# Bringing the forget gate's sum into the max scores on VectorE instead of by one-hot matmuls

## Chip, cores and metric

The kernel runs on all 8 cores of one Trainium2 chip. Each core computes 64 of the 512 tokens and everything that these need of the tokens before them; the cores exchange nothing. The metric is the device time of the slowest core, in microseconds.

## What is computed

A two-layer decoder: forgetting attention and an MLP, then sliding-window attention and an MLP. The change touches only the first attention. Cut to it:

```python
log_f = jax.nn.log_sigmoid(proj[..., 3 * hw:] + b_f)        # per token and head
c = jnp.cumsum(log_f, axis=1).transpose(0, 2, 1)            # (heads, tokens)
s = jnp.einsum('bqhd,bkhd->bhqk', q[:, t0:t1], k[:, :t1]) * scale
s = s + c[:, :, t0:t1, None] - c[:, :, None, :t1]
s = jnp.where(mask, s, -jnp.inf)
p = jax.nn.softmax(s, axis=-1)
o = jnp.einsum('bhqk,bkhd->bqhd', p, v[:, :t1])
```

The softmax subtracts each query's largest score, so c of the query falls out, and minus c of the key stays. There are 16 heads of 64 channels and 512 keys.

## The kernel before

Projections run in three passes on a high and a low part of each number (fp32r), so each weight tile (1 MB, 128 x 2048) is loaded by SP's queue, copied to its high part by ScalarE (L539, `high(t)`), and its low part is made in two halves by VectorE (L812) and GpSimd (L463), `low(t)`. The queue loads tiles in order, each load waiting until its slot's last tile is done with (`load(t)`).

The first attention works on pairs of heads, `i` = 0 to 7. TensorE makes keys (`keys`) and queries (`queries`) of a pair two or three pairs ahead. VectorE scales them (`qk_raw`, `qk_refine`, `qk_norm`: c_raw, c_sq, c_y, c_n), and ScalarE copies the normed ones (`qk_high`: k_hl L618, q_hh L623 and L624). Scores are then made twice:

- `max_scores(i)` on TensorE: queries on the partitions, keys along the row, one bank of 384 or 512 keys for each of two query blocks and two heads, from the high parts alone. A bank is a matmul of the scores (L1296), a matmul with a one-hot row of the identity that adds row 2i + e of `negc_r`, minus the gate's sum, to all partitions (L1297), and a mask (L1298).
- `maxima(i)` on VectorE reduces each bank to minus its largest score (L942, L943; second head first). `max_diag` on ScalarE puts these on a diagonal (L609, L610).
- `scores(i)` on TensorE: keys on the partitions, all three terms, the diagonal through ones, the mask (L1312 to L1317). `exps` on ScalarE (L641) adds minus the gate's sum there by the activation's bias, from `negc_t`. `outputs` and `dens` (L1327, L1335) and on VectorE `probs_sum` (p_sum), `q_low` (q_ll L934) and `outs` (a reciprocal L959, and o_f L963) finish a pair.

Every engine's order is written out by hand. VectorE's for pair i is: outs(i-1), qk_refine(i+1), qk_norm(i+1), maxima(i), qk_raw(i+2), o_low(i-1), low(i+7), sq_low(i+2), probs_sum(i), q_low(i+1). ScalarE's is: qk_rstd_steps(i+1), high(i+7), key copies(i+1), diagonal of pair i's second head, query copies(i+1), the other diagonal, o_high(i-1), exps(i, 0), qk_square(i+2), exps(i, 1). TensorE's is: max_scores(i) with queries(i+2) around its last bank, scores(i), half of keys(i+3), head_sums(i+2), outputs(i), dens(i), the rest of keys(i+3); for pairs 5 to 7, values and projections stand in place of the keys and queries that are no more.

The gate's sum is made once before the pairs: VectorE scans it into `g_c` (16 rows of 512, L987), subtracts it (fourth step of `gate_vstep`), copies it to `negc_r` (L993), and TensorE turns `g_c` into `negc_t` (L1397). low(3) comes behind that copy in VectorE's order.

Of the kernel before, what the change touches and what calls it, by code (L numbers as in the profile page):

```python
# [23 lines left out]
ALU = mybir.AluOpType  # L24
ACT = mybir.ActivationFunctionType
F32 = mybir.dt.float32
# [4 lines left out]
P = 128  # L31
# [3 lines left out]
HEADS = 16  # L35
# [128 lines left out]
def build(nc, x, tiles, w_gate, gains_in, b_f, sinks_in, rel_bias, consts, pad, pad_window, out):  # L164
    with ExitStack() as ctx:
# [24 lines left out]
        def sem(name):  # L190
            return ctx.enter_context(nc.semaphore(name))
# [23 lines left out]
        masks_r = sb("masks_r", [P, MASKS], F32R)  # L215
        negc_r = sb("negc_r", [P, T], F32R)
        negc_t = sb("negc_t", [P, TB, HEADS])
# [20 lines left out]
        raw = [at(f"raw{s}", [P, TILE], F32, off) for s, off in enumerate(slot_off)]  # L238
        split_off = [ring_off + 8 * TILE * s for s in range(RING)] + [area + 8 * TILE * s for s in range(2)]

        raw_first = raw[0][:].rearrange("p (k n) -> p k n", k=KC)
# [64 lines left out]
        ps = ctx.enter_context(nc.psum_tensor("ps", [P, 8 * 512], F32))  # L306
        ext = nc.dram_tensor("ext", [HEADS, HOTS], F32, kind="Internal").ap()

        def two_banks(b, c, n):
# [14 lines left out]
        def bank(b, c=0, n=512):  # L324
# [20 lines left out]
                             "x_refined", "x_r_ready", "x_turned", "v_r_ready"))  # L345
        wg_hi_ready, wg_lo_ready, gate_turned, gate_step, gate_vstep, negc_ready, negc_turned, negc_t_ready = (
            sem(n) for n in ("wg_hi_ready", "wg_lo_ready", "gate_turned", "gate_step", "gate_vstep", "negc_ready",
                             "negc_turned", "negc_t_ready"))
# [50 lines left out]
        def _(sp):  # L399
# [8 lines left out]
            def load(t):  # L408
                s = raw_slot(t)
                before = tile_before(t)  # L410
                if before is None and s == GATE_SLOT:

                    sp.wait_ge(o_lo_ready, PAIRS)
                elif before is None and s == INPUT_SLOT:

                    sp.wait_ge(tile_used, KV0 + 1)
                elif before is None and BASE_SLOTS + LATE_SLOTS <= s < INPUT_SLOT:

                    sp.wait_ge(tile_used, SPLIT_TILES[RING_ORDER[(s - BASE_SLOTS - LATE_SLOTS) // 2]][-1] + 1)
                elif before is None and BASE_SLOTS <= s < INPUT_SLOT:  # L420

                    sp.wait_ge(o_lo_ready, PAIRS)
                elif before is not None and before < N_SPLIT:

                    sp.wait_ge(lo_dve, before + 1)
                    sp.wait_ge(lo_pool, before + 1)
                elif before is not None:

                    sp.wait_ge(tile_used, before + 1)
                sp.dma_start(raw[s][:], tiles[t]).then_inc(landed[s], 16)  # L430

            for t in range(N_TILES):
                if t:
                    load(t)
                if t == 1:
                    sp.dma_start(kept[:], consts[:, 0:C_KEPT]).then_inc(consts_landed, 16)
# [369 lines left out]
        def _(dve):  # L806
# [16 lines left out]
            V.memset(warm_up[:], 0.0).then_inc(cleared, 1)  # L823
            dve.wait_ge(cleared, 1)
            V.tensor_copy(negc_r[:], warm_up[:, 0:T]).then_inc(cleared, 1)
            def fold(squares, added):
# [110 lines left out]
            def maxima(i):  # L937

                for n, e in enumerate(HEAD_ORDER):
                    dve.wait_ge(max_scored, 2 * i + n + 1)  # L940
                    b = 4 + 2 * e
                    V.tensor_reduce(neg_max[:, i % 2, e, 0:1], bank(b, 0, 3 * P), AX_X, ALU.max, negate=True)  # L942
                    V.tensor_reduce(neg_max[:, i % 2, e, 1:2], bank(b + 1), AX_X, ALU.max, negate=True).then_inc(max_found, 1)  # L943

# [45 lines left out]
            V.tensor_tensor(g_c[:], pad_sb[:], g_c[:], ALU.subtract).then_inc(gate_vstep, 1)  # L990
            dve.wait_ge(gate_vstep, 4)
            dve.wait_ge(cleared, 2)
            V.tensor_copy(negc_r[0:HEADS, :], g_c[:]).then_inc(negc_ready, 1)  # L993
            low(3)
# [223 lines left out]
        def _(pe):  # L1218
# [61 lines left out]
            def max_scores(i, blocks=MAX_BLOCKS):  # L1280
# [7 lines left out]
                for e, n in blocks:  # L1288
                    hd = 2 * i + e
                    pick = ident_r[:, hd:hd + 1].to_broadcast([P, P])  # L1290
                    if i and e == 0 and n == 0:

                        pe.wait_ge(o_ready, i)
                    keys_n = 3 * P if n == 0 else T
                    dst = bank(4 + 2 * e + n, 0, keys_n)
                    mm(dst, q_hh[:, i % 2, e, OWN * n:OWN * n + P], k_hl[:, i % 2, e, 0:keys_n], start=True, stop=False)  # L1296
                    mm(dst, pick, negc_r[:, 0:keys_n], start=False, stop=False)  # L1297
                    ins = mm(bank(4 + 2 * e + n, keys_n - P, P), ident_r[:], mask_n[n], start=False, stop=True)  # L1298
                    if n == e:

                        ins.then_inc(max_scored, 1)
# [92 lines left out]
            pe.wait_ge(v_r_ready, 1)  # L1394
            pe.wait_ge(negc_ready, 1)
            for kb in range(TB):
# [348 lines left out]
```

## Time and profile before

| | us |
|---|---|
| median of 2 timed runs | 481.69 (478.50 and 484.89) |
| the profiled execution | 478.97 |
| its span, slowest core (core 3) | 477.2 |
| spans of the eight cores | 464.1 to 477.2 |

Every number of the trace below is of that one profiled execution and of core 3. The first attention's pairs run from about 77 to 207 us of the span. "Busy" of TensorE includes modelled ends of matmuls that overlap, so the start of one instruction to the start of the next says more than its duration.

### The profile page before, as it was taken

Reading aid. Unit: us, or ns where it says so; the run is one execution under the profiler, and the core shown is the slowest. Engines: PE = TensorE matmul, PEld = TensorE weight load, DVE = VectorE, ACT = ScalarE, POOL = GpSimd, SP = SyncE. Lnnn points to the kernel's source line nnn. Section 1 sums busy time; section 2 is a strip of 40 time slices with the busy share of each in tenths; the row PEclk is TensorE's granted clock in tenths of the full one; section 3 lists DMA queues with packets and bytes.
Section 4 is the critical chain, followed back from the end, with each engine's and each line's share of the span. In section 5 each row is a group of like instructions: output and inputs, shape, how many; then the busy total and the mean of one; then the engine's idle time right before and its main releaser. Section 6 shows DMA issues by size and latency. Waiting matters only on the chain.

```text
span 477.2 us, 7263 instructions; the slowest of 8 cores (464.1 to 477.2 us)
## 1 busy us (share of the span) xinstructions
PE 462.8 (97%) x2910; PEld 385.2 (81%) x2910; DVE 287.6 (60%) x427; ACT 235.9 (49%) x403; POOL 169.3 (35%) x97
## 2 busy tenths in 40 slices
PE   5799999999999999999999999999999999999997
PEld 4779999889888999999999999999999575333332
DVE  2778846889999978699886545555572254211100
ACT  2854557787778755655866556453541134110000
POOL 0222333033303313113897887768683300000000
PEclk8699999999999999998888888999999999988999
DMA  7993630233122012279976645667987999999970
GB/s 139 353 327 130 191 128 36 88 96 70 78 91 88 19 72 90 88 229 325 336 255 214 229 178 180 220 224 247 317 310 259 310 319 352 341 350 349 345 286 22
DMA packets 17105, 98.78 MB, mean 207 GB/s; under 512 B 2064, under 2 KB 4512, under 8 KB 5808
## 3 DMA queue, kind: packets, MB, share of 16 engines
q1 hardware_dynamic: 17040, 98.31, 61.5%
q8 instruction: 23, 0.38, 0.3%
q14 instruction: 10, 0.08, 0.1%
q10 hardware_dynamic: 32, 0.02, 0.0%
HBM read 98.04 MB, written 0.28 MB: 206 GB/s over the span
## 4 chain that ended last, share of the span: by engine, by line
PE 72%; DVE 14%; ACT 8%; DMA 2%; issue 2%; SPq 0%; DVEq 0%
PE ps L1340 24%; PE ps L1525 15%; PE ps L1341 10%; ACT p_t L641 3%; PE ps L1245 3%; PE ps L1246 2%; PE ps L1247 2%; DMA raw<-tiles 2%; DVE w_lo L812 2%; PE ps L1597 2%; DVE den L959 1%; ACT k_hl L618 1%; PE ps L1229 1%; DVE q_ll L934 1%; PE ps L1230 1%
## 5 line engine op out<-in xcount | busy, mean ns | idle before, releaser
L463 POOL TENSOR_TENSOR w_lo<-raw,w_hi 128x768 fp32r<-128x768 f32 (+2 forms) x47 | 118.2, 2517 | 86.3 <-ACT w_hi L539 85.8
L539 ACT ACTIVATE w_hi<-raw 128x2048 fp32r<-128x2048 f32 x47 | 89.5, 1910 | 36.7 <-PE ps L1341 31.7
L812 DVE TENSOR_TENSOR w_lo<-raw,w_hi 128x1280 fp32r<-128x1280 f32 (+2 forms) x47 | 82.7, 1761 | 32.2 <-ACT w_hi L539 32.2
L1340 PE MATMUL ps<-xg_hl,w_hi 128*128 128x384 f32 x256 | 84.2, 400 | 0.7 <-DVE w_lo L812 0.6
L1340 PE MATMUL ps<-r_hl,w_hi 128*128 128x384 f32 x256 | 73.6, 362 | 0.0
L1341 PE MATMUL ps<-xg_hl,w_lo 128*128 128x192 f32 x256 | 68.3, 267 | 0.0
L1341 PE MATMUL ps<-r_hl,w_lo 128*128 128x192 f32 x256 | 64.4, 251 | 0.0
L1341 PEld LDWEIGHTS ps<-xg_hl,w_lo 128*128 128x128 f32 x256 | 56.5, 221 | 0.0
L1340 PEld LDWEIGHTS ps<-xg_hl,w_hi 128*128 128x128 f32 x256 | 55.1, 215 | 1.6 <-DVE w_lo L812 1.2
L483 POOL TENSOR_TENSOR k_hl<-c_n,k_hl 64x512 fp32r<-64x512 f32 x16 | 20.6, 1288 | 86.9 <-ACT k_hl L618 85.3
L1341 PEld LDWEIGHTS ps<-r_hl,w_lo 128*128 128x128 f32 x256 | 49.4, 193 | 0.0
L1340 PEld LDWEIGHTS ps<-r_hl,w_hi 128*128 128x128 f32 x256 | 48.5, 190 | 0.0
L1525 PE MATMUL ps<-raw,xg_b 128*64 128x512 f32 x128 | 33.5, 681 | 0.0
L1525 PE MATMUL ps<-raw,r_b 128*64 128x512 f32 x128 | 29.1, 614 | 0.0
L1245 PE MATMUL ps<-w_hi,xn_hl 128*128 128x256 f32 x96 | 27.7, 288 | 0.0
L1246 PE MATMUL ps<-w_hi,xn_hl 128*128 128x256 f32 x96 | 27.1, 283 | 0.0
L1247 PE MATMUL ps<-w_lo,xn_hl 128*128 128x256 f32 x96 | 27.1, 283 | 0.0
L1229 PE MATMUL ps<-xn_hl,w_hi 128*128 128x512 f32 x64 | 26.1, 408 | 0.2 <-DVE w_lo L812 0.2
L1525 PEld LDWEIGHTS ps<-raw,xg_b 128*64 128x64 f32 x128 | 9.8, 152 | 19.6 <-issue 19.4
L1230 PE MATMUL ps<-xn_hl,w_hi 128*128 128x512 f32 x64 | 25.0, 391 | 0.0
L1231 PE MATMUL ps<-xn_hl,w_lo 128*128 128x512 f32 x64 | 25.0, 391 | 0.0
L1525 PEld LDWEIGHTS ps<-raw,r_b 128*64 128x64 f32 x128 | 9.3, 141 | 18.4 <-issue 18.4
(248 smaller groups left out, 952.5 us busy)
## 6 DMA issues: line engine op xcount, KB each, us to landing
raw<-tiles SPq DMA_DIRECT2D x88, 1024.0 KB, 9.5
x_in<-x SPq DMA_DIRECT2D x2, 512.0 KB, 10.7
x_in<-x SPq DMA_DIRECT2D x1, 768.0 KB, 11.9
h<-x SPq DMA_DIRECT2D x1, 768.0 KB, 19.5
hk<-ext SPq DMA_DIRECT2D x2, 384.0 KB, 8.9
raw<-tiles SPq DMA_DIRECT2D x2, 256.0 KB, 11.4
ctemp<-consts SPq DMA_DIRECT2D x1, 480.0 KB, 9.8
raw<-tiles SPq DMA_DIRECT2D x1, 384.0 KB, 12.4
```

Of the source, the lines that this page charges most:

```text
L463: G.tensor_tensor(w_lo[split_slot(t)][:, c], raw[raw_slot(t)][:, c], w_hi[split_slot(t)][:, c].bitcast(F32), ALU.subtract).then_inc(lo_poo ...
L539: A(w_hi[split_slot(t)][:], raw[raw_slot(t)][:], ACT.Copy).then_inc(w_hi_ready, 1)
L812: V.tensor_tensor(w_lo[split_slot(t)][:, c], raw[raw_slot(t)][:, c], w_hi[split_slot(t)][:, c].bitcast(F32), ALU.subtract).then_inc(lo_dve, 1)
L1229: mm(dst, st_hi, mv_hi, start=start, stop=False)
L1230: mm(dst, st_hi, mv_lo, start=False, stop=False)
L1231: return mm(dst, st_lo, mv_hi, start=False, stop=stop)
L1245: mm(dst, xn_hi[:, k, tok], wh[:, k, :], start=k == 0, stop=False)
L1246: mm(dst, xn_lo[:, k, tok], wh[:, k, :], start=False, stop=False)
L1247: ins = mm(dst, xn_hi[:, k, tok], wl[:, k, :], start=False, stop=k == KC - 1)
L1340: mm(dst, st_hi, mv, start=start, stop=False)
L1341: return mm(dst[:, 0:W], st_lo, mv[:, 0:W], start=False, stop=stop)
L1525: ins = mm(ps[OWN * half:OWN * half + OWN, 512 * dst_bank:512 * dst_bank + 512], st, w[:, 512 * half:512 * half + 512], start=start, stop= ...
```

## The change

The four one-hot matmuls of a pair go, with `negc_r` and the two copies that filled it. Instead SP's queue writes `g_c` to memory once (`c_rows`), and for each pair a DMA whose source repeats with step 0 brings its two rows to all 128 partitions (`bias`, 512 KB, two buffers in the space of a weight slot that is still free then). `maxima` becomes one custom VectorE instruction per bank: score plus bias, times -1, written back over the scores, and the minimum kept. TensorE's turning of `g_c` waits for `g_c` itself.

```diff
+        bias, = stack(slot_off[FREE_SLOT], ("bias", [P, 2, 2, T], F32))
+        c_rows = nc.dram_tensor("c_rows", [HEADS, T], F32, kind="Internal").ap()
...
-                if before is None and s == GATE_SLOT:
+                if before is None and s in (GATE_SLOT, FREE_SLOT):
 
                     sp.wait_ge(o_lo_ready, PAIRS)
...
+            def bias_load(i):
+
+                src = bass.AP(c_rows.tensor, 2 * i * T, [[0, P], [1, 2 * T]])
+                if i >= 2:
+                    sp.wait_ge(max_found, 2 * i - 2)
+                if i:
+                    sp.wait_ge(bias_landed, 16 * i)
+                sp.dma_start(bias[:, i % 2].rearrange("p e n -> p (e n)"), src).then_inc(bias_landed, 16)
+
             for t in range(N_TILES):
                 if t:
                     load(t)
+                if t == AHEAD:
+                    sp.wait_ge(bias_row_stored, 16)
+                    sp.wait_ge(gate_vstep, 4)
+                    sp.dma_start(c_rows, g_c[:]).then_inc(bias_row_stored, 16)
+                    sp.wait_ge(bias_row_stored, 2 * 16)
+                    bias_load(0)
+                    bias_load(1)
+                if 0 <= t - AHEAD - BASE_SLOTS < PAIRS - 2:
+                    bias_load(t - AHEAD - BASE_SLOTS + 2)
...
-            dve.wait_ge(cleared, 1)
-            V.tensor_copy(negc_r[:], warm_up[:, 0:T]).then_inc(cleared, 1)
...
             def maxima(i):
 
+                dve.wait_ge(bias_landed, 16 * (i + 1))
                 for n, e in enumerate(HEAD_ORDER):
                     dve.wait_ge(max_scored, 2 * i + n + 1)
-                    b = 4 + 2 * e
-                    V.tensor_reduce(neg_max[:, i % 2, e, 0:1], bank(b, 0, 3 * P), AX_X, ALU.max, negate=True)
-                    V.tensor_reduce(neg_max[:, i % 2, e, 1:2], bank(b + 1), AX_X, ALU.max, negate=True).then_inc(max_found, 1)
+                    for block, keys_n in enumerate((3 * P, T)):
+                        s = bank(4 + 2 * e + block, 0, keys_n)
+                        ins = V.tensor_tensor_reduce(out=s, in0=s, in1=bias[:, i % 2, e, 0:keys_n], scale=-1.0, scalar=-4 * MASK_NEG,
+                                                     op0=ALU.add, op1=ALU.min, accum_out=neg_max[:, i % 2, e, block:block + 1])
+                    ins.then_inc(max_found, 1)
...
-            dve.wait_ge(gate_vstep, 4)
-            dve.wait_ge(cleared, 2)
-            V.tensor_copy(negc_r[0:HEADS, :], g_c[:]).then_inc(negc_ready, 1)
...
-                    hd = 2 * i + e
-                    pick = ident_r[:, hd:hd + 1].to_broadcast([P, P])
...
-                    mm(dst, pick, negc_r[:, 0:keys_n], start=False, stop=False)
...
-            pe.wait_ge(negc_ready, 1)
+            pe.wait_ge(gate_vstep, 4)
```

## Rows read from the trace of the kernel before

**Rows 1.** The page of the slowest core: TensorE's busy time, and the chain by engine.
```profile
PE 462.8 (97%) x2910; PEld 385.2 (81%) x2910; DVE 287.6 (60%) x427; ACT 235.9 (49%) x403; POOL 169.3 (35%) x97
...
PE 72%; DVE 14%; ACT 8%; DMA 2%; issue 2%; SPq 0%; DVEq 0%
```

**Rows 2.** Busy time by stretch: length, engines' us, granted clock, DMA share, GB/s.
```profile
94.00:110.00 16.00, 15.79 (x106) 13.79 (x105) 14.73 (x25) 12.12 (x25) 4.34 (x3) 1.00 0.42 104
```

**Rows 3.** The chain in order of time, 104 to 122 us: start, us, what.
```profile
105.81 1.36 DVE den L959
...
110.42 0.63 ACT k_hl L618
...
111.73 0.35 ACT diag L609
...
114.71 1.18 ACT p_t L641 x4
...
118.65 0.57 DVE p_sum L950
...
121.60 1.35 DVE den L959
```

**Rows 4.** Timeline of TensorE, second head's scores in pair 1: start, us.
```profile
98.75 0.36 PE L1312 MATMUL ps<-q_hh,k_hl 128*128 128x192 f32 x1 [0.21 <-ACT diag L610]
```

**Rows 5.** Timeline of ScalarE, pair 0: the second diagonal and the first exponentials.
```profile
81.74 0.39 ACT L610 ACTIVATE diag<-kept,neg_max 128x128 fp32r<-128x128 f32 x1
83.09 1.30 ACT L641 ACTIVATE p_t<-ps,negc_t 128x192 f32<-128x192 f32 x4 [0.96 <-PE ps L1317]
```

**Rows 6.** The chain in order of time, 154 to 222 us.
```profile
161.86 0.36 PE ps L1312
...
175.35 0.18 PE ps L1297
...
175.88 0.24 PE ps L1297
...
190.80 0.17 PE ps L1297
```

**Rows 7.** Timeline of TensorE: first score matmul of a head, pairs 0, 6, 7.
```profile
82.89 0.30 PE L1312 MATMUL ps<-q_hh,k_hl 128*128 128x192 f32 x1
...
181.49 0.30 PE L1312 MATMUL ps<-q_hh,k_hl 128*128 128x192 f32 x1
...
194.21 0.27 PE L1312 MATMUL ps<-q_hh,k_hl 128*128 128x192 f32 x1
```

**Rows 8.** Timeline of ScalarE: pair 6's second diagonal, pair 7's first.
```profile
180.43 0.39 ACT L610 ACTIVATE diag<-kept,neg_max 128x128 fp32r<-128x128 f32 x1
...
193.09 0.39 ACT L610 ACTIVATE diag<-kept,neg_max 128x128 fp32r<-128x128 f32 x1
```

**Rows 9.** Timeline of VectorE, 104 to 122 us: start, us, idle before and releaser.
```profile
110.77 0.68 DVE L943 TENSOR_REDUCE neg_max<-ps 128x1 f32<-128x512 f32 x1
111.37 0.55 DVE L942 TENSOR_REDUCE neg_max<-ps 128x1 f32<-128x384 f32 x1
...
113.02 0.69 DVE L902 TENSOR_TENSOR c_raw<-ps,x_r 128x512 f32<-128x512 f32 x1 [0.50 <-PE ps L1267]
...
118.65 0.56 DVE L950 TENSOR_TENSOR p_sum<-p_t 128x384 f32<-128x384 f32 x1 [0.27 <-ACT p_t L641]
```

**Rows 10.** Groups by line and form: busy us, mean ns of one, idle before.
```profile
L987 DVE TENSOR_TENSOR_SCAN g_c<-g_ones,g_z 16x512 f32<-16x512 f32 x1 | 1.2, 1214 | 0.0
```

**Rows 11.** One line's instructions, the second attention's exponentials: ns min/median/max.
```profile
L778 ACT ACTIVATION_READ_ACCUMULATOR p_b<-ps,b_max x8: 193/201/212, 390.8 to 396.8; 128x1 f32 x8
```

**Rows 12.** Weight loads of SP's queue from 40 to 110 us.
```profile
L430 SPq DMA_DIRECT2D raw<-tiles x6: 327/328/328, 47.7 to 101.8; - x6
...
DMA to landing us min/median/max: 4.6/5.0/7.3
```

**Rows 13.** Timeline of VectorE, pair 0's first maximum.
```profile
78.22 0.56 DVE L942 TENSOR_REDUCE neg_max<-ps 128x1 f32<-128x384 f32 x1 [1.13 <-PE ps L1298]
```

More of the change, by code:

```diff
@@ L215, in build @@
         masks_r = sb("masks_r", [P, MASKS], F32R)
-        negc_r = sb("negc_r", [P, T], F32R)
         negc_t = sb("negc_t", [P, TB, HEADS])
@@ L345, in build @@
                              "x_refined", "x_r_ready", "x_turned", "v_r_ready"))
-        wg_hi_ready, wg_lo_ready, gate_turned, gate_step, gate_vstep, negc_ready, negc_turned, negc_t_ready = (
-            sem(n) for n in ("wg_hi_ready", "wg_lo_ready", "gate_turned", "gate_step", "gate_vstep", "negc_ready",
+        wg_hi_ready, wg_lo_ready, gate_turned, gate_step, gate_vstep, bias_landed, negc_turned, negc_t_ready = (
+            sem(n) for n in ("wg_hi_ready", "wg_lo_ready", "gate_turned", "gate_step", "gate_vstep", "bias_landed",
                              "negc_turned", "negc_t_ready"))
```

## The prediction, made before the kernel was run

> **What bounds the kernel now.** I read the page of the slowest core first: TensorE is busy nearly all of the span, and 72% of the chain that ended last runs over it [rows 1]. Read alone, that says that matmuls taken out are time taken out. The change acts only in the first layer's attention, so I next took the busy time by stretches. In a 16 us stretch of the attention TensorE is busy 15.79 us and VectorE 14.73 us, at a granted clock of 1.00, its 2.4 GHz level [rows 2]. Two engines are near full here, so the page can't say which sets the pace.
>
> The chain of work inside one pair's period can. From one reciprocal to the next it takes 121.60 - 105.81 = 15.79 us, and it goes: VectorE (reciprocal, o_f, refine, normed keys and queries), then ScalarE (key copies at 110.42, diagonal of the first head at 111.73, query copies, second diagonal, exponentials from 114.71), then VectorE again (p_sum at 118.65) [rows 3]. No TensorE work stands in it, and its pieces follow each other within a few hundredths of a microsecond. TensorE is only the neighbour: it waits once per period, about 0.2 us, for the second head's diagonal [rows 4]. So from the first exponentials at 83.09 to the scores of pair 5's second head at 161.86, which is five periods of 15.8 us, the bound is a ring over VectorE and ScalarE in which TensorE has slack. At either end it is otherwise. The first exponentials wait 0.96 us for TensorE [rows 5], and from 161.86 on the chain stays on TensorE until the attention's end, over the one-hot matmuls of pairs 6 and 7 too [rows 6].
>
> **The change, part by part.**
>
> *One-hot matmuls out (L1297).* On the chain one of 384 columns stands for 0.17 to 0.18 us, one of 512 for 0.24 us [rows 6]. Four per pair, two of each: 0.83 us, over eight pairs 6.6 us of TensorE. Their weight loads run beside other matmuls and are not added. What this is worth depends on the pair:
> - Pair 0: its four go before the first scores, which TensorE sets. The diagonals must not take its place: the second is done at 81.74 + 0.39 = 82.13 [rows 5], where the second head's scores would start at 82.89 - 0.83 = 82.06 [rows 7] instead; it moves earlier itself, because its maxima start earlier. Gain 0.8 us.
> - Pairs 1 to 5: TensorE's wait for the diagonal grows from 0.2 [rows 4] to about 1.0 us per period. Gain 0.
> - Pair 6: the second head's scores started at 181.49 [rows 7] with the diagonal ready at 180.43 + 0.39 = 180.82 [rows 8]; the slack is 0.67 us, so of 0.83 us about 0.6 is kept, since this diagonal hangs on the key and query copies, not on TensorE.
> - Pair 7: scores start at 194.21 [rows 7], the first diagonal was ready at 193.09 + 0.39 = 193.48 [rows 8]: slack 0.73 us, and the first head's two one-hot matmuls (0.42 us) stand ahead of this diagonal, so it comes earlier by that. Gain 0.8 us.
> Sum of this part: 0.8 + 0.6 + 0.8 = 2.2 us.
>
> *Maxima on VectorE (L942, L943).* Four TENSOR_REDUCE per pair become four operations that read the scores and the bias, write the sum back to PSUM and leave the minimum beside it. None stands in the trace. The plain reduce takes 0.68 us for 512 elements and starts 111.37 - 110.77 = 0.60 us ahead of the next; a two-source operation from PSUM (c_raw) takes 0.69 us for 512 [rows 9]. So the lower bound is no cost, by the reduce row (a gain is excluded: the same elements pass). The upper bound is half rate: the scan, the one operation here that feeds its result back, takes 1.21 us for 512 elements [rows 10] against that 0.68; that is 0.53 us more per 512, 0.40 per 384, 1.86 us per pair. Between them stands reading the running result out: on ScalarE that is an instruction of its own of 201 ns [rows 11]. I take 0.1 us more per operation, half of that as the read overlaps its neighbours, 0.4 us per pair. I stay near the lower bound because a running minimum needs only its own last value, as a reduce does.
>
> The Trainium skill ("DVE: opcode table, instruction layouts, handler registers and perf-mode slots", Datapath and trigger behaviour) says that a stage which reads its own last result runs without a bubble and that the built-in scan, which sends it further back, runs at half rate. By that rule the operation keeps the reduce's rate; by the scan row it would not, and the sum would be that of rival 2.
>
> Is 0.4 us hidden? VectorE sits idle 0.50 us behind the maxima (until the queries come from TensorE, which after the change come 0.8 us earlier) and 0.27 us before p_sum, 0.77 us per period in all [rows 9]. So its load fits. The tighter place is ScalarE's first diagonal: the head's second reduce ends at 110.77 + 0.68 = 111.45 and the diagonal starts at 111.73 [rows 3, 9], 0.28 us of cover. Two operations at 0.1 more, a late read-out, and one more wait (for the bias) use nearly all of it. I allow 0.04 us per period that leaks through, 0.2 us over five. Once the cover is gone each further 0.1 us per operation costs 0.2 us per period, 1.0 us in all.
>
> *The bias rows.* New on SP's queue: one DMA of g_c to memory (32 KB), and eight of 512 KB that spread two heads' rows over 128 partitions. The first three stand behind load(7), issued at 47.7 [rows 12]. That load waits for low(3), which stands behind the gate's sum in VectorE's order, so the wait for gate_vstep is over by then. The rows' write queues behind load(7) (landing 4.6 to 7.3 us [rows 12]); taking that upper value for it and for each of the three new transfers (which are smaller), bias 0 lands by 47.7 + 3 x 7.3 = 69.6, bias 1 by 77. The first maxima start at 78.22 [rows 13] and need bias 0 only: 8.6 us of cover at worst. load(8) is held until bias 0 has landed, at most to 70 us, and in ScalarE's order its tile is split behind pair 0's exponentials, past 83.09 [rows 5], which leaves it 13 us for a landing of at most 7.3; tiles 9 and 10 are due a period and two later. Later bias_load(i+2) stands behind load(11+i), whose own wait (for low(7+i)) already lies behind maxima(i), so its wait for max_found holds up nothing, and it has a period of 15.8 us and more to land. The DMA engines are 0.42 busy or less there [rows 2]; half a megabyte more per period (33 GB/s) collides with nothing. Cost 0; without the cover every microsecond late at pair 0 is one lost. The new wait in FREE_SLOT's load asks for what loads ahead of it in the queue already asked: 0.
>
> *negc_r gone.* VectorE loses the copy to negc_r (512 elements) and a copy in the idle start. TensorE's transposes wait for g_c instead, but TensorE reached them without a wait, busy on values. Gain 0; low(3) comes up to 0.4 us earlier and nothing waits for it.
>
> **The sum.** 2.2 - 0.2 = 2.0 us less. All that follows the attention hangs on its end, and the late loads start on the same signal, so the shift carries through. The profiled execution took 478.97 us (span 477.2 plus 1.8 around it), which gives 477.0. The median of the two timed runs is 481.69, 2.7 us above; they lie 6.4 us apart. On the median's basis: 481.7 - 2.0 = 479.7 us.
>
> **Rivals.**
> 1. *TensorE bound throughout.* Then all 6.6 us come off: 475.1. For it: 97% busy. Against: five periods whose chain has no TensorE in it, and its wait for the diagonal.
> 2. *Slower: VectorE takes over.* At half rate a pair costs 1.86 us more; 0.77 of it is idle time, so the ring grows by 1.1 us, five times 5.5 us; pairs 0 and 7 lose about 0.5 us each of their gain as their diagonals come late. 5.5 + 1.0 - 2.2 = +4.3: 486.0. It decides from 0.2 us extra per operation, where the added 0.8 us per pair fills the idle 0.77, and head 1's cover is overrun: at 0.3 us the ring grows 0.4 us or so a period and the whole is even. The Trainium skill ("VectorE: DVE Perf Modes", Two Vector instructions with no wait between them) counts an operation that writes its accumulator out as two instructions, the operation and a read. Here that would make eight instructions of four on VectorE.
>    A milder form of this rival: 0.2 to 0.3 us more per operation, result within 1 us of before, 481.
> 3. *Bias late.* If the 512 KB spreads took 17 us instead of 7, pair 0 would wait and load(8) after it: some 10 us once, 490. Against: 1 MB loads land in at most 7.3 us there, and what is new reads rows of 4 KB.
> 4. *The change does nothing anywhere:* 481.7, if diagonals absorb the ends too.
>
> **How the numbers follow.** Forecast (479.7, own range 478 to 481 around the median's basis): 0.48. Rival 1: 0.08. Rival 2 at half rate: 0.16; its mild form with rival 4: 0.22. Rival 3 and worse (an operation still slower than the scan): 0.06. The range reaches from rival 1 with a little to spare to rival 2: 475.5 to 487. It leaves out about half of rival 1 and rival 3 with worse, which with the scatter of the runs comes to 0.2. Two per cent, 9.6 us, is about what a measurement of this kernel can tell from no change. Faster by more than that needs over the whole TensorE saving: 0.02. Slower by more needs rival 3 or an operation near twice the scan's price: 0.05. Within: 0.93.
>
> **What the next profile would show.** L1297 gone and each pair's max scores 0.83 us shorter; the period between reciprocals of pairs 0 to 5 still 15.8 us; TensorE's wait for the diagonal about 1 us per period; the first p_t about 0.8 us earlier; the new operation near 0.7 us, its idle behind it gone; no wait of VectorE for the bias DMA. I am wrong if the period has moved either way: shorter means TensorE was in the ring, longer means that the operation costs more than its cover.

## The result, and the profile after

| | before | after |
|---|---|---|
| median | 477.2 us (37 runs, 474.5 to 484.89) | 475.1 us (38 runs, 473.65 to 518.74) |
| ratio to before | | 0.9962, 95% interval [0.995, 0.9974] |
| the profiled execution | 478.97 us | 476.46 us |
| its span (core 3) | 477.2 us | 474.7 us |

The change saves 1.8 us (1.2 to 2.4 by the interval), 0.4%: within 2%, and clearly not zero. The ratio leaves out slow runs such as the one of 518.74 us, in which the four cores of one die had a granted clock of 0.82 where core 3 has 0.94 otherwise; the two medians, over all runs, lie 2.1 us apart. The predicted saving was 2.0 us. The predicted time, 479.7 us, is 4.6 us too high, and 475.1 us lies just under the range's lower end of 475.5.

The page of the changed kernel, slowest core (busy time, the chain by engine, the spreads of the bias rows), and from the view of its DMAs the write of `c_rows` (KB each, us to landing).

```profile
PE 458.2 (97%) x2878; PEld 380.2 (80%) x2878; DVE 287.2 (60%) x457; ACT 235.5 (50%) x403; POOL 169.0 (36%) x97
...
PE 75%; DVE 11%; ACT 8%; issue 3%; DMA 2%; SPq 0%; POOL 0%; DVEq 0%
...
bias<-c_rows SPq DMA_DIRECT2D x8, 512.0 KB, 7.4
...
c_rows<-g_c SPq DMA_DIRECT2D x1, 32.0 KB, 5.7
```

32 matmuls and 4.6 us of TensorE's busy time are gone, against 1.8 us of time: most of what was taken out was not on the path. The stretch that [rows 2] shows of before, here of after:

```profile
94.00:110.00 16.00, 15.20 (x102) 13.10 (x101) 14.67 (x30) 12.38 (x26) 4.38 (x4) 1.00 0.52 130
```

TensorE is busy 15.20 us of the 16 instead of 15.79. The 0.6 us went into waits. The waits of core 3 from 78 to 206 us: us in total, times, longest.

```profile
PE ps L1327 <- ACT diag L630: 3.2, 10, 0.6
...
PEld ps L1327 <- ACT diag L630: 2.1, 6, 0.4
```

L1327 is the scores' first term (L1312 before), L630 the diagonal. Together 5.3 us, of which 0.2 us lies in pair 6; the rest is 1.0 us a period in pairs 1 to 5, where the prediction had "about 1.0". The ring itself is the one of [rows 3]. The chain of waits in order of time, 104 to 122 us:

```profile
104.23 1.36 DVE den L980
...
108.84 0.63 ACT k_hl L638
...
110.15 0.35 ACT diag L629
...
113.13 1.18 ACT p_t L661 x4
...
117.04 0.57 DVE p_sum L971
...
119.99 1.36 DVE den L980
```

Reciprocal to reciprocal it takes 119.99 - 104.23 = 15.76 us, against 15.79. Nothing is gained where 20 of the 32 matmuls stood. In place of the reduces of [rows 9], VectorE now shows (timeline, 104 to 122 us):

```profile
108.73 0.56 DVE L962 CUSTOM_DVE_ANT_0 ps<-ps,bias 128x384 f32<-128x384 f32 x1
109.20 0.14 DVE L962 DVE_READ_ACCUMULATOR2_ANT neg_max<- 128x1 f32 x1
109.20 0.73 DVE L962 CUSTOM_DVE_ANT_0 ps<-ps,bias 128x512 f32<-128x512 f32 x1
109.85 0.14 DVE L962 DVE_READ_ACCUMULATOR2_ANT neg_max<- 128x1 f32 x1
109.85 0.60 DVE L962 CUSTOM_DVE_ANT_0 ps<-ps,bias 128x384 f32<-128x384 f32 x1
...
111.02 0.69 DVE L920 TENSOR_TENSOR c_raw<-ps,x_r 128x512 f32<-128x512 f32 x1
...
113.16 1.03 DVE L989 TENSOR_TENSOR o_hl<-o_f,o_hl 128x192 fp32r<-128x192 f32 x1 [0.60 <-ACT o_hl L667]
```

The new operation of 512 elements starts 109.85 - 109.20 = 0.65 us ahead of the next, where the reduce took 0.60. The minimum is read out by an instruction of its own, but that one starts together with the next operation, so it costs next to nothing. The queries' c_raw now follows at once; the idle time has moved to o_hl.

Where the 1.8 us are: I measure the attention's length on core 3 from its first mask matmul (77.38 before, 76.39 after) to the first add into h (207.22 and 204.43). It is 129.84 us before and 128.04 after, and within 0.1 us of these on the other seven cores. By the reciprocals of the eight pairs, 0 to 7:

| stretch | before | after | difference |
|---|---|---|---|
| first mask to reciprocal 0 | 12.68 | 12.09 | -0.59 |
| reciprocals 0 to 5 | 82.10 | 82.02 | -0.08 |
| 5 to 6 | 16.74 | 16.27 | -0.47 |
| 6 to 7 | 13.44 | 12.87 | -0.57 |
| reciprocal 7 to h | 4.88 | 4.79 | -0.09 |

The sum is -1.80, and one one-hot matmul of 384 columns (0.17 us) stood ahead of the first mask. The timeline of ScalarE in pair 0, against [rows 5]:

```profile
80.76 0.39 ACT L630 ACTIVATE diag<-kept,neg_max 128x128 fp32r<-128x128 f32 x1
81.50 1.30 ACT L661 ACTIVATE p_t<-ps,negc_t 128x192 f32<-128x192 f32 x4 [0.35 <-PE ps L1332]
```

And the timeline of SP's queue, 40 to 60 us, with the landing of the `bias` DMAs from the view of that tile:

```profile
46.86 0.38 SPq L449 DMA_DIRECT2D c_rows<-g_c  x1
52.53 3.78 SPq L441 DMA_DIRECT2D bias<-c_rows  x2
56.41 0.85 SPq L432 DMA_DIRECT2D raw<-tiles  x2
...
DMA to landing us min/median/max: 3.4/7.4/8.1
```

The second spread is issued once the first has landed, so the first lies in memory before 56.4 us; VectorE's first operation that reads it starts at 77.1. No wait of VectorE for a bias DMA stands in the trace.

### The profile page after: what moved, and what is told of

It is laid out like the page before. It is cut to its first block, busy times and chain, and to the rows that moved or that the text cites. A ratio compares the mean times of both kernels' runs of the same rounds, so it can differ in the third digit from the quotient of the medians.

```text
span 474.7 us, 7252 instructions; the slowest of 8 cores (462.4 to 474.7 us)
## 1 busy us (share of the span) xinstructions
PE 458.2 (97%) x2878; PEld 380.2 (80%) x2878; DVE 287.2 (60%) x457; ACT 235.5 (50%) x403; POOL 169.0 (36%) x97
## 4 chain that ended last, share of the span: by engine, by line
PE 75%; DVE 11%; ACT 8%; issue 3%; DMA 2%; SPq 0%; POOL 0%; DVEq 0%
PE ps L1355 24%; PE ps L1540 15%; PE ps L1356 10%; ACT p_t L661 3%; PE ps L1263 3%; PE ps L1264 2%; PE ps L1265 2%; DMA raw<-tiles 2%; PE ps L1612 2%; DVE den L980 1%; ACT k_hl L638 1%; DVE q_ll L952 1%; PE ps L1247 1%; PE ps L1248 1%; PE ps L1249 1%
## 5 line engine op out<-in xcount | busy, mean ns | idle before, releaser
L832 DVE TENSOR_TENSOR w_lo<-raw,w_hi 128x1280 fp32r<-128x1280 f32 (+2 forms) x47 | 81.5, 1736 | 32.8 <-ACT w_hi L559 32.8
## 6 DMA issues: line engine op xcount, KB each, us to landing
raw<-tiles SPq DMA_DIRECT2D x2, 256.0 KB, 10.3
```

Source lines behind the costliest of these rows:

```text
L832: V.tensor_tensor(w_lo[split_slot(t)][:, c], raw[raw_slot(t)][:, c], w_hi[split_slot(t)][:, c].bitcast(F32), ALU.subtract).then_inc(lo_dve, 1)
```

## The experiments

They ran on three chips where the kernel before takes 464.9 to 465.6 us at granted clocks of 0.98 to 1.00; where the result was measured, the two slowest cores run at 0.94. Inside the attention the granted clock is 1.00 there too, so lengths compare (but for the step from pair 5 to 6 in e5 and e10, see there). "Period" is the mean step between the reciprocals of pairs 0 to 4. All runs in one table (ratio to the kernel before on the same chip; the rest from core 3 of the profiled execution, e5 from core 7):

| run | ratio [95%] | attention | period | 4 to 5 | 5 to 6 | 6 to 7 |
|---|---|---|---|---|---|---|
| before | 1 | 129.84 | 15.78 | 19.00 | 16.74 | 13.44 |
| after | 0.9962 [0.995, 0.9974] | 128.04 | 15.76 | 19.00 | 16.27 | 12.87 |
| e1_all | 0.9996 [0.9982, 1.001] | 129.94 | 15.79 | 19.01 | 16.75 | 13.44 |
| e2_mid | 0.9966 [0.9948, 0.9983] | 128.19 | 15.79 | 19.01 | 16.25 | 12.87 |
| e3_ends | 1.0005 [0.9992, 1.0019] | 129.92 | 15.79 | 19.01 | 16.74 | 13.44 |
| e4_plain | 0.9967 [0.9955, 0.9979] | 128.12 | 15.79 | 19.01 | 16.22 | 12.86 |
| e5_after_qlow | 1.0104 [1.0084, 1.0125] | 134.88 | 16.55 | 19.75 | 19.32 | 12.93 |
| e6_before_qlow | 1.0134 [1.0115, 1.0153] | 135.96 | 16.82 | 20.03 | 17.77 | 13.58 |
| e7_head1 | 1.0029 [1.0016, 1.0042] | 130.77 | 16.10 | 19.33 | 16.52 | 13.57 |
| e8_head0 | 0.998 [0.9969, 0.9992] | 128.47 | 15.77 | 19.00 | 16.23 | 13.22 |
| e9_pool | 0.9962 [0.9948, 0.9976] | 128.01 | 15.76 | 18.99 | 16.22 | 12.87 |
| e10_all_after | 1.0027 [1.0009, 1.0046] | 129.46 | 15.55 | 20.04 | 17.77 | 12.94 |
| e11_all_before | 1.009 [1.0065, 1.0115] | 133.98 | 16.35 | 20.03 | 17.80 | 13.58 |
| e12_limited | 0.9913 [0.9897, 0.9929] | 126.92 | 15.56 | 19.01 | 16.24 | 12.93 |

The theory: the pairs of the ring (1 to 5, where VectorE and ScalarE set the period) absorb the matmuls whole, and the gain comes from pairs 0, 6 and 7. The rivals: TensorE's time counts everywhere and something else gave most of it back; or the VectorE operation or the DMAs cost what the ring gained.

### Where the matmuls count: e1, e2, e3

The one-hot matmul is put back into the changed kernel, over a tile of zeros, in all pairs (e1), in pairs 1 to 5 (e2), or in pairs 0, 6 and 7 (e3).

```diff
                     mm(dst, q_hh[:, i % 2, e, OWN * n:OWN * n + P], k_hl[:, i % 2, e, 0:keys_n], start=True, stop=False)
+                    if i in (0, 6, 7):       # e3; range(1, 6) in e2; always in e1
+                        mm(dst, pick, negc_r[:, 0:keys_n], start=False, stop=False)
```

> The changed kernel with the four one-hot matmuls per pair put back in all eight pairs, on a negc_r of zeros (so the result stays), while the bias DMAs and VectorE's new operation remain. Ring theory (only pairs 0, 6 and 7 are set by TensorE): all of the gain goes, the attention (first mask matmul to first h add) is back from 128.0 us to 129.8 or up to 0.2 above it, ratio to the kernel before 1.000 +- 0.001. Rival (the gain comes from elsewhere: the copies to negc_r gone, a shorter way to the first pair): stays at a ratio of 0.996, 128.0 us.

> As e1_all, but the one-hot matmuls of zeros only in pairs 1 to 5. Ring theory: they cost nothing, 128.0 us for the attention, ratio 0.996; TensorE's wait for the diagonal falls from about 1.0 to 0.2 us per period. Rival (TensorE bounds every pair): five eighths of the matmuls come back, +4 us, or at least five eighths of the gain goes, ratio 0.9985 or more.

> As e1_all, but the one-hot matmuls of zeros only in pairs 0, 6 and 7. Ring theory: all of the gain goes, attention 129.8 us, ratio 1.000 +- 0.001. Rival (every pair counts alike): three eighths of the gain go, attention 128.7 us, ratio 0.9975.

Measured: e1 is the kernel before again, to 0.04% in time and 0.1 us in the attention. So everything that the change brings besides the matmuls, costs and gains together, comes to nothing. e2 puts 20 matmuls back (4.15 us at the durations of [rows 6]) and stays at the changed kernel's time; e3 puts 12 back and loses all of it. Timelines of VectorE, first e2, then e3, the reciprocals of pairs 5 and 6:

```profile
170.16 1.36 DVE L983 RECIPROCAL den<-ps 128x192 f32<-128x192 f32 x1 [3.14 <-PE ps L1358]
...
186.41 1.36 DVE L983 RECIPROCAL den<-ps 128x192 f32<-128x192 f32 x1
```

```profile
170.25 1.36 DVE L983 RECIPROCAL den<-ps 128x192 f32<-128x192 f32 x1 [3.14 <-PE ps L1358]
...
186.99 1.35 DVE L983 RECIPROCAL den<-ps 128x192 f32<-128x192 f32 x1
```

16.25 against 16.74 us: the ends carry the gain, the middle none. The waits of e2 show TensorE's slack taken up again (core 3, 78 to 206 us; L1335 is the scores' first term here), 1.7 us in all where the changed kernel has 5.3:

```profile
PEld ps L1335 <- ACT diag L631: 1.4, 6, 0.4
...
PE ps L1335 <- ACT diag L631: 0.3, 1, 0.3
```

### What the new operation and the DMAs cost: e4

The DMAs, the bias and the custom operation go; a plain reduce stands in their place. This leaves the gate's sum out of the first attention altogether (in `negc_t` it is multiplied by 0, in place of a copy). Cut to `maxima`:

```diff
-                dve.wait_ge(bias_landed, 16 * (i + 1))
...
-                        s = bank(4 + 2 * e + block, 0, keys_n)
-                        ins = V.tensor_tensor_reduce(out=s, in0=s, in1=bias[:, i % 2, e, 0:keys_n], scale=-1.0, scalar=-4 * MASK_NEG,
-                                                     op0=ALU.add, op1=ALU.min, accum_out=neg_max[:, i % 2, e, block:block + 1])
+                        ins = V.tensor_reduce(neg_max[:, i % 2, e, block:block + 1], bank(4 + 2 * e + block, 0, keys_n), AX_X, ALU.max,
+                                              negate=True)
```

> The changed kernel without any bias: no write of c_rows, no bias DMA, the plain TENSOR_REDUCE in maxima as before, and negc_t multiplied by zero, so the forget gate's sum is left out of the first attention. Ring theory: VectorE's 0.05 us more per operation and the nine DMAs were hidden, so this is equal to the changed kernel within 0.3 us (attention 127.8 to 128.1 us, ratio 0.9955 to 0.997). Rival (the new operation and the transfers eat part of the gain): 1 us or more below the changed kernel, ratio 0.994 or less.

Measured: 0.9967 and 128.12 us on core 3 (127.96 to 128.04 on the others), the changed kernel's values. To within about 0.1 us of the attention, operation and DMAs are hidden whole. The groups by form of the changed kernel say how small the operation's own price is (busy us, mean ns of one); the reduce of 512 had 0.68 us [rows 9]:

```profile
L962 DVE CUSTOM_DVE_ANT_0 ps<-ps,bias 128x512 f32<-128x512 f32 x16 | 11.7, 732 | 0.0
...
L962 DVE CUSTOM_DVE_ANT_0 ps<-ps,bias 128x384 f32<-128x384 f32 x16 | 9.3, 580 | 1.7 <-PE ps L1313 1.7
...
L962 DVE DVE_READ_ACCUMULATOR2_ANT neg_max<- 128x1 f32 x32 | 4.6, 142 | 0.0
```

### How much cover was left: e7, e8

Rival 2 had the operation overrunning its cover. One spare reduce of 384 elements (some 0.47 us start to start) per pair goes ahead of the head whose diagonal is needed first (e7), or ahead of the other head (e8).

```diff
                     dve.wait_ge(max_scored, 2 * i + n + 1)
+                    if n == 0:       # e7; n == 1 in e8
+                        V.tensor_reduce(spare[:, i:i + 1], bank(4 + 2 * e, 0, 3 * P), AX_X, ALU.max)
```

> The changed kernel with one plain reduce of 384 elements more per pair (0.46 us start to start), in front of the maxima of the head whose diagonal ScalarE needs first. Theory: the cover of this diagonal, some 0.1 us now, is overrun, so the ring grows by 0.3 to 0.4 us per period, 1.5 to 2.2 us in all, ratio to the kernel before 0.9995 to 1.001. Rival (VectorE's total load is what counts, and it has over 1 us idle per period): nothing, ratio 0.996.

> The same extra reduce of 0.46 us, but in front of the other head's maxima, whose diagonal ScalarE reaches 2 us later. Theory: it disappears in VectorE's idle time behind the maxima, period 15.75 us, ratio 0.996. Rival (VectorE is full): each pair 0.46 us longer, +2 us or more, ratio 1.000.

Measured: the same work costs 0.34 us a period ahead of the first head (16.10) and 0.01 ahead of the second (15.77); over the whole, 1.0029 against 0.998. ScalarE's timeline of e7:

```profile
110.63 0.35 ACT L630 ACTIVATE diag<-kept,neg_max 128x64 fp32r<-128x64 f32 x1 [0.36 <-DVE neg_max L965]
```

The cover of the first diagonal in the changed kernel is 110.15 - (109.85 + 0.14) = 0.16 us, of the 0.28 before; 0.47 less 0.16 is 0.31, near the 0.34 found. So what counts in the ring is where in VectorE's order an operation stands, not what idle time is there in all. In both runs pair 7 lost too (13.57 and 13.22 against 12.87). In the changed kernel ScalarE already waits for VectorE before both of pair 7's diagonals, so neither head has cover there. I had expected nothing there from e8, and less in all from e7.

### Taking VectorE's work out of the ring: e5, e6, e9

The ring ends with q_ll (1.4 us) between p_sum and the reciprocal, while VectorE idles earlier in the period. e5 moves `q_low(i + 1)` in front of `o_low(i - 1)` in the changed kernel, e6 does the same in the kernel before.

```diff
+                if i + 1 < PAIRS:
+                    q_low(i + 1)
                 if i:
...
                 probs_sum(i)
-                if i + 1 < PAIRS:
-                    q_low(i + 1)
```

> The changed kernel with q_low(i+1) moved on VectorE from behind probs_sum(i) (inside the ring) to in front of o_low(i-1), into VectorE's idle time behind the maxima. Ring theory: the ring loses up to 1.5 us per period, until something else bounds it: TensorE's own work per period, about 15.55 - 0.83 = 14.7 us, or VectorE's. I expect a period of 14.8 to 15.2 us instead of 15.75, some 3 to 5 us off the whole, ratio to the kernel before 0.986 to 0.990. Rival (TensorE or the diagonals bound the period anyway): period 15.75, ratio 0.996.

> The kernel before with the same move of q_low. Ring theory: TensorE, with the one-hot matmuls still in it, needs about 15.5 us per period and takes over at once, so only 0.2 to 0.3 us per period comes off, 1 to 1.5 us in all, ratio 0.997 to 0.998; the one-hot matmuls' price in pairs 1 to 5 then shows as the difference to e5. Rival (TensorE has real slack in the kernel before): the same gain as between the changed kernel and e5, ratio 0.991 or less.

Measured: both are slower by 1.0 and 1.3%, and the period grew to 16.55 and 16.82 us. A plain miss. VectorE's timeline of e5 (core 7), then GpSimd's:

```profile
113.36 2.86 DVE L952 TENSOR_TENSOR q_ll<-c_n,q_hh 64x192 fp32r<-64x192 f32 x4
...
121.66 1.36 DVE L980 RECIPROCAL den<-ps 128x192 f32<-128x192 f32 x1 [1.19 <-PE ps L1350]
```

```profile
113.28 1.58 POOL L483 TENSOR_TENSOR w_lo<-raw,w_hi 128x640 fp32r<-128x640 f32 x1
```

q_ll takes 1.50 us in its old place and 2.86 here. GpSimd's operation ends at 113.28 + 1.58 = 114.86, which is 1.50 after q_ll began; 1.36 us follow, 0.14 less than q_ll takes alone. So it stood still until GpSimd had ended, but for a first 0.14 us of work. The changed kernel has the same at o_hl: 1.03 us in the rows above, 0.36 elsewhere. GpSimd there:

```profile
112.41 1.56 POOL L483 TENSOR_TENSOR w_lo<-raw,w_hi 128x640 fp32r<-128x640 f32 x1
```

It ends at 113.97, and o_hl 0.22 us later, at 114.19. In the kernel before it is the last of the three `qk_raw` operations, an add of two halves of c_sq in SBUF (0.36 us in the changed kernel), that stands still. VectorE, then GpSimd:

```profile
114.21 1.57 DVE L907 TENSOR_TENSOR c_raw<-c_sq 128x192 f32<-128x192 f32 x1
```

```profile
114.00 1.56 POOL L463 TENSOR_TENSOR w_lo<-raw,w_hi 128x640 fp32r<-128x640 f32 x1
```

The step from pair 5's reciprocal to pair 6's varies between the cores of e5: 17.8 us on three, 19.3 on four (core 7 among them), 20.7 on core 6. Part of e5's loss is therefore not the ring's; the traces under e10 below show what it is.

e9 tests the standstill: in the changed kernel GpSimd's part of low(i + 7) waits for the signal that the reciprocal's input is there, so it runs beside the reciprocal, which reads PSUM.

```diff
+                if i < 5:
+                    pool.wait_ge(den_done, i + 1)
                 low(i + AHEAD)
```

> The changed kernel with GpSimd's low(i+7) of pairs 0 to 4 held back until den_done of the pair, so that it runs beside VectorE's reciprocal, which reads PSUM, and not beside o_low. Port theory (a VectorE instruction with both sources in SBUF doesn't get on while a GpSimd instruction runs, one with a source in PSUM does): VectorE's o_low falls from about 1.0 to 0.36 us in pairs 1 to 5, the reciprocal keeps its 1.35 us beside GpSimd, and the period stays 15.75 us, because ScalarE's part of the ring is as long as before; ratio 0.996. Rival (the long o_low is a wait for something else): o_low stays at 1.0 us, or the reciprocal grows by GpSimd's 1.56 us and the whole by 5 us or more.

Timelines of e9, VectorE and GpSimd:

```profile
112.16 0.36 DVE L991 TENSOR_TENSOR o_hl<-o_f,o_hl 128x192 fp32r<-128x192 f32 x1 [0.61 <-ACT o_hl L669]
...
118.99 1.35 DVE L982 RECIPROCAL den<-ps 128x192 f32<-128x192 f32 x1
```

```profile
118.99 1.57 POOL L483 TENSOR_TENSOR w_lo<-raw,w_hi 128x640 fp32r<-128x640 f32 x1 [7.66 <-issue]
```

o_hl is back at 0.36 us, and the reciprocal, with GpSimd starting in the same instant, takes the 1.35 it always takes. The time is unchanged (0.9962), because o_hl is not on the ring.

### The moves together: e10, e11, e12

e10 is e9 with the move of e5, and with the keys split 3 and 5 instead of 4 and 4 between their two places in TensorE's order. e11 is the same on the kernel before. e12 keeps e9's wait and the new split, and makes the q_low move in the ring alone:

```diff
+                if i < 5:
+                    q_low(i + 1)
                 if i:
...
-                if i + 1 < PAIRS:
+                if 5 <= i < PAIRS - 1:
                     q_low(i + 1)
...
-                keys(i + 3, 0, 4)
+                keys(i + 3, 0, 3)
...
-                keys(i + 3, 4, KC)
+                keys(i + 3, 3, KC)
```

> The changed kernel with three moves together: GpSimd's low as in e9_pool, q_low(i+1) in front of o_low(i-1), and TensorE's keys(i+3) split 3 and 5 instead of 4 and 4 around head_sums, outputs and dens. Theory: q_low now meets no GpSimd instruction and takes its 1.5 us in VectorE's idle time; the ring then runs over p_sum, dens and the reciprocal; period 15.0 to 15.2 us instead of 15.75, 2.5 to 3.5 us off the changed kernel, ratio to the kernel before 0.989 to 0.991. Rival (q_low's place itself, not GpSimd, made e5_after_qlow slow): period 16.5 us again, ratio 1.010.

> The kernel before with the same three moves. Theory: TensorE needs about 15.5 us per period with the one-hot matmuls in, so the period falls to 15.5 us at best, 1 us in all, ratio 0.997 to 0.999; against e10_all_after the one-hot matmuls then cost in pairs 1 to 5 too. Rival (TensorE doesn't bound it there either): the same gain as e10_all_after has over the changed kernel, ratio 0.993 or less.

> The changed kernel with three moves of VectorE's and GpSimd's order, in the pairs of the ring alone: GpSimd's low part of the weights (i+7) waits until the reciprocal's input is read, q_low(i+1) stands in front of o_low(i-1) for i below 5 only, and the keys are split 3 and 5 between the two places. In the kernel with the same moves in all pairs the period fell to 15.55 us from 15.75, but pairs 5 to 7 lost 2 us and more, since there the late q_low ran beside GpSimd. Theory (the loss was the last pairs' alone): periods of 15.55 us for pairs 1 to 5, then the steps of the changed kernel (19.0, 16.2, 12.9), so 0.8 to 1.0 us under the changed kernel, whose ratio to the kernel before was 0.996 to 0.9975: 0.993 to 0.9955. Rival (what the ring gains is given back where the two orders meet, because the last pairs' operations wait for TensorE and not for VectorE): periods of 15.55 us, but a longer step at pair 5, and a ratio of 0.996 or more.

Measured, e10: a miss. The period falls, but to 15.55 only, and the last pairs lose more than that brings. Since e10 holds GpSimd back and changes the split of the keys at once, no run says how much of the step from e5's 16.55 belongs to either. Why it stops at 15.55 stands in e10's chain (core 3, in order of time, 118 to 135 us):

```profile
125.83 0.69 DVE c_raw L922
...
127.37 0.26 DVE q_ll L954
...
132.50 1.34 PE ps L1344 x16
```

From the pair before, TensorE works through keys, max scores and queries until 125.83; VectorE then makes qk_raw, q_ll, o_low and its weights' low part; and TensorE's sums, outputs and `dens` wait for that. So q_ll is out of its old place, but it stands in a new ring over TensorE and VectorE. The timelines of e10 in pair 6, VectorE and GpSimd:

```profile
178.59 2.68 DVE L954 TENSOR_TENSOR q_ll<-c_n,q_hh 64x192 fp32r<-64x192 f32 x4
```

```profile
178.35 1.56 POOL L483 TENSOR_TENSOR w_lo<-raw,w_hi 128x640 fp32r<-128x640 f32 x1
```

There GpSimd isn't held back, and q_ll stands still again. o_hl, now behind it, comes late, and TensorE waits 1.6 us for o_hl on every core. What follows differs between cores. The timeline of TensorE on core 2, then its busy time by stretch (granted clock third from the end), and the same stretch of core 3:

```profile
182.33 0.66 PE L1357 MATMUL ps<-o_hl,w_hi 128*128 128x384 f32 x1 [1.62 <-DVE o_hl L991]
```

```profile
184.00:186.00 2.00, 2.00 (x10) 1.72 (x10) 1.93 (x3) 0.00 (x0) 1.49 (x1) 0.50 0.00 0
```

```profile
184.00:186.00 2.00, 2.00 (x22) 1.73 (x19) 1.92 (x2) 0.00 (x0) 1.08 (x1) 1.00 0.71 254
```

Behind the wait the granted clock fell from 1.00 to 0.50, TensorE's 1.2 GHz level, on six of the eight cores, and stayed at 1.00 on cores 3 and 4. The step from 5 to 6 is 17.8 us on those two, 19.3 to 19.4 on five, and 20.67 on core 2, the slowest. So the table's row, from core 3, shows e10 at its best: the attention takes 129.5 us on cores 3 and 4, 131.0 to 131.2 on five and 132.3 on core 2, and that makes the ratio 1.0027. In e5, behind the same wait of 1.6 us, the clock is 0.50 for a while on the five cores with the longer step, and stays at 1.00 on the three with 17.8 us. Why some cores fall and others don't, no run shows.

e11's period is 16.35 us, 0.80 more than e10's: with TensorE in the ring, the four one-hot matmuls (0.83 us) cost nearly their full time in each of its periods.

e12 keeps the period, 15.56, and gets the tail back: the step from 5 to 6 is 16.2 to 16.3 us on all eight cores. VectorE's timeline, the reciprocals of pairs 1, 2 and 5:

```profile
102.80 1.36 DVE L982 RECIPROCAL den<-ps 128x192 f32<-128x192 f32 x1 [1.15 <-PE ps L1354]
...
118.36 1.36 DVE L982 RECIPROCAL den<-ps 128x192 f32<-128x192 f32 x1 [1.11 <-PE ps L1354]
...
168.47 1.36 DVE L982 RECIPROCAL den<-ps 128x192 f32<-128x192 f32 x1 [3.14 <-PE ps L1354]
```

The reciprocal now waits for TensorE (`dens`) in pairs 0 to 5, where before only pair 5's did. The ratio of 0.9913 is 4.0 us under the kernel before (3.3 to 4.8), below the 0.993 that I had set as its lower end, and its interval lies clear of the changed kernel's: it beats both. The attention accounts for 129.84 - 126.92 = 2.9 us of that. The mean over all eight cores' spans fell by 3.2 us (460.95 in 7 runs of before, 457.75 in 5 of e12). The rest of the 4.0 us, about 1 us, I can't place.

## Why the prediction was right or wrong

**The step that failed is the last one of the sum**: "On the median's basis: 481.7 - 2.0 = 479.7 us." The saving was right in size and the level under it was not. Of the two timed runs one, 484.89 us, turned out the highest of 37; their median is 477.2. From that, 477.2 - 2.0 = 475.2, and 475.1 was measured. The text had the evidence in hand, a profiled execution at 478.97 us beside a timed run at 478.50, and two timed runs 6.4 us apart. It took the basis that a single high run had lifted; the other basis that it worked out gave 477.0, inside the range and 1.9 us too high. The lower end of the range carried the same error: it reached only to rival 1, itself reckoned from 481.7. The scatter of the runs entered the chance of a miss, not the range, though the basis was uncertain (478.5 to 484.9) by more than the whole effect.

**Pair 0, 0.8 us.** Right: 0.59 behind the first mask and 0.17 ahead of it, 0.76. ScalarE's wait for TensorE at the first exponentials fell from 0.96 to 0.35.

**Pairs 1 to 5, 0.** Right. The period is 15.76 for 15.79 (single steps, as above), TensorE's wait for the diagonal grew to 1.0 us a period, and e2 shows it by putting the matmuls back there for nothing.

**Pair 6, 0.6 us.** Right at its place: the second head's scores start 179.21 - 170.50 = 8.71 us behind reciprocal 5, where they started 181.49 - 172.16 = 9.33 behind, 0.62 earlier and held by the diagonal. But 0.3 of it is lost right behind them. The next matmuls read o_hl of pair 5; before, they start 183.05 - 172.16 = 10.89 behind reciprocal 5, after, 181.09 - 170.50 = 10.59. The changed kernel's timelines there, VectorE, GpSimd and TensorE's weight loads:

```profile
179.44 1.36 DVE L989 TENSOR_TENSOR o_hl<-o_f,o_hl 128x192 fp32r<-128x192 f32 x1
```

```profile
179.03 1.56 POOL L483 TENSOR_TENSOR w_lo<-raw,w_hi 128x640 fp32r<-128x640 f32 x1
```

```profile
181.06 0.19 PEld L1355 LDWEIGHTS ps<-o_hl,w_hi 128*128 128x128 f32 x1 [0.22 <-issue]
```

o_hl stands still beside GpSimd until 180.59 and ends at 180.80, just too late for TensorE, which now comes earlier. This is read from the trace, which names no releaser there ("issue"): o_hl ends 10.3 us behind reciprocal 5 in both kernels, and TensorE follows it by 0.6 us before and 0.3 after. No run takes the standstill away in pair 6, so that it costs these 0.3 us is argued, not shown. The step missed a consumer other than the diagonal.

**Pair 7, 0.8 us.** Right: from pair 6's projection matmuls to pair 7's scores it is 194.21 - 183.05 = 11.16 us before and 191.45 - 181.09 = 10.36 after, 0.80 less. One detail was wrong: the diagonal hardly moves against reciprocal 6 (4.58 and 4.54 us behind it), and 0.14 us of slack are left.

**VectorE's operation, 0.1 us more each, and a leak of 0.2 us in the ring.** Mis-sized on the safe side. It costs 0.05 us more from start to start, it uses 0.12 of the 0.28 us of cover, and the five periods came out 0.08 us shorter, not 0.2 longer. The Trainium skill ("DVE: opcode table, instruction layouts, handler registers and perf-mode slots", Datapath and trigger behaviour) had a running result that reads only itself go without a bubble, and the trace agrees: 0.65 us for 512 elements, where half rate would have been near the scan's 1.21. That closes rival 2 at half rate. The Trainium skill ("VectorE: DVE Perf Modes", Two Vector instructions with no wait between them) counts such an operation as two instructions. The trace agrees in the count (x16, x16 and x32 in the groups), but not in what I feared from it, since the read of 0.14 us starts with the next operation.

**"Its idle behind it gone."** Half right: the 0.50 us ahead of c_raw are gone, and 0.60 stand ahead of o_hl instead. The idle time of 0.77 us that I counted was not all of it either: over 1 us more was hidden in the add of c_sq that stood still beside GpSimd. And rival 2 took its threshold of 0.2 us extra per operation from the idle 0.77 as well as from head 1's cover: e7 and e8 show that in the ring the cover ahead of the first diagonal decides alone.

**The bias rows, 0.** Right, with more room than reckoned: in place before 56.4 us (bound 69.6), needed at 77.1.

**Rivals.** Rival 1's time, 475.1, is the very number that was measured. That is chance: it was 481.7 less 6.6 us, and 1.8 us were saved. TensorE bound throughout falls with e2 and e3, bias late with the trace, "nothing anywhere" with the interval. Taken together, the attention gives 0.76 in pair 0, 0.08 in the ring, and 0.47 + 0.57 + 0.09 = 1.13 in pairs 6 and 7 for the 1.4 foreseen: 1.97 us for 2.0. That it comes so near is partly luck: the 0.3 us lost in pair 6 were made up by the leak of 0.2 that did not come and by small gains elsewhere.

## What to carry to other kernels

Count removed work only in the stretches whose chain runs over that engine; here 12 of 32 matmuls carried the whole gain, and after another bound was moved (e10 against e11) the other 20 were worth 0.8 us a pair. When an effect is smaller than the spread of the few runs that one has, predict the difference and treat the level as a term with its own range: two runs 6 us apart don't fix it, and an execution from the profile is one more sample of it. Work moved off one engine's path can also cost through a wait that it gives TensorE: in e10 1.6 us of waiting were followed by the lower clock level on six cores, and one core's trace didn't show it. What an added operation costs is read from the cover of the one result that is needed first, not from the engine's idle time.

## What the runs showed of the hardware

A VectorE instruction with both inputs in SBUF stood still while a GpSimd instruction ran: q_ll 2.86 us for 1.50 (e5), o_hl 1.03 and 1.36 for 0.36 (after), while the reciprocal, which reads PSUM, took its 1.35 us beside GpSimd (e9). The new operation, with scores from PSUM and the bias from SBUF, kept its time too: 0.73 us for 512 elements, with GpSimd at work or without. Where VectorE's part of the weights began 0.04 us ahead of GpSimd's (changed kernel, 197.94 us), it was GpSimd that stood still, 3.0 us for 1.56. The Trainium skill ("SBUF — State Buffer", Who interferes with whom) has the rule that two SBUF inputs on VectorE contend with a GpSimd instruction that reads SBUF, while at most one, outside the modes that use both ports, does not; the traces of the attention agree. The stall stands in the profile as busy time of VectorE, so it is found only by laying one instruction's duration beside another of the same shape.

In e10 and e5 TensorE's granted clock fell to 0.50, its 1.2 GHz level, on some cores behind a wait of 1.6 us, and not on others behind the same wait.

The level of one and the same kernel differed more between places of measuring than by any change made here: 477.2 us where the result was taken, with a granted clock of 0.94 on the two slowest cores, and 464.9 to 465.6 on the three chips of the experiments, at 0.98 to 1.00.
